# Mixture-of-experts decoder block: another load order from expert 16 on, projection inside experts 26 to 29, last expert in halves, last stage by token tile

### Which function is being tuned?

```python
# mixture of experts; each token goes to 4 of 32 experts
gu = xb @ w_up[e] + b_up[e]                  # 1024 -> 2048
x_glu, x_lin = jnp.split(gu, 2, axis=-1)
x_glu = jnp.minimum(x_glu, SWIGLU_LIMIT)
x_lin = jnp.clip(x_lin, -SWIGLU_LIMIT, SWIGLU_LIMIT)
act = x_glu * jax.nn.sigmoid(SWIGLU_ALPHA * x_glu) * (x_lin + 1.0)
y = act @ w_down[e] + b_down[e]              # 1024 -> 1024
x = x + moe_ffn(...)                         # y weighted by the gate of each token
# input embedding and last norm
h = rms_norm(x, ple_norm[i])
x = x + jax.nn.sigmoid(h @ ple_gate_w[i]) * (p[i] @ ple_proj_w[i])
return rms_norm(x, final_norm)
```

### Which lines change?

From expert 16 on the loads are in the order up, down of the same expert, and the switch is made with a stretch in which up and down units alternate. The last unit of up weights of expert 31 comes in two rows, each with its own semaphore. The projection `p @ ple_proj_w` moves from the last expert into experts 26 to 29, a quarter of its columns each, ahead of the last up unit, and its result is kept where its weights were. The last expert has functions of its own: the activation is multiplied, transposed and copied in two halves, the result of expert 30 is combined ahead of the last up unit and ahead of the down product, and VectorE instead of ScalarE copies the result. The last stage transposes, scales and splits each token tile by itself, and the passes over the column tiles and ScalarE's sigmoids and squares are in another order. Lines that only rename a variable, and the path for an expert with more than 64 tokens, which these inputs do not take, are left out below.

```diff
@@ -97,9 +97,9 @@
...
-FINAL_BANK = [4, 5, 6, 7, 1]
-PROJ = [(0, 0), (0, 1), (1, 0), (1, 1)]
-EARLY_LOADS = 22
+FINAL_BANK = [6, 7, 4, 5, 0]
+EARLY_LOADS = 16
+PROJ_FIRST, PROJ_PARTS = 26, 4
...
-        ple_proj = up_ring[:, 5:6, :].rearrange("p a (b c) -> p (a b) c", b=TT)
+        ple_w = b_rest[:, :].rearrange("p (c n) -> p c n", c=2)
+        ple_proj = b_rest[:, :].rearrange("p (a n) -> p a n", a=TT)
         ple_sig = up_ring[:, 8:9, :].rearrange("p a (b c) -> p (a b) c", b=TT)
         final_out = up_ring[:, 9:10, :].rearrange("p a (b c) -> p (a b) c", b=TT)
         final_gain = work[:, 0:1024]
...
+
+        def final_columns(a, k):
+
+            return ps[:, 2 * a + k // 4, P * (k % 4):P * (k % 4 + 1)]
 
...
                 load_up(0, c, 0)
             for c in range(HI_SLOT // 2, TEMP_SLOT // 2):
                 load_up(1, c - UP_UNITS, 1)
-            def refill_up(q, j, e):
-
-                for c in range(UP_UNITS):
+            def refill_up(q, j, e, units=range(UP_UNITS)):
+
+                for c in units:
                     sp.wait_ge(up_used, UP_UNITS * (q - 2) + c + 1)
                     load_up(j, c, e)
 
-            def refill_down(q, e):
-
-                for c in range(DOWN_UNITS):
+            def refill_down(q, e, units=range(DOWN_UNITS)):
+
+                for c in units:
                     sp.wait_ge(down_used, DOWN_UNITS * (q - 1) + c + 1)
                     load_down(c, e)
+
+            def load_last_rows(j, e):
+
+                c = UP_UNITS - 1
+                rows = expert_w_up[0, e].rearrange("(c p r) n -> p c r n", p=P, r=UP_ROWS)
+                for r in range(UP_ROWS):
+                    landed = last_row_loaded if r == 0 else up_loaded[UP_UNITS * j + c]
+                    sp.dma_start(up_ring[:, 2 * (UP_UNITS * j + c) + r, :], rows[:, c, r, :]).then_inc(landed, 16)
 
             def load_gate():
 
@@ -527,11 +547,25 @@
             sp.wait_ge(b_parts_ready, 1)
             sp.dma_start(b_rest[:, :].rearrange("p (c n) -> p c n", c=2),
                          ple_proj_w[0].rearrange("(c p) n -> p c n", p=P)).then_inc(ple_proj_loaded, 16)
-            refill_down(EARLY_LOADS - 1, EARLY_LOADS - 1)
-            with sp.Fori(EARLY_LOADS // 2, N_EXP // 2) as i:
+            e = EARLY_LOADS
+            refill_up(e, 0, e)
+            refill_down(e - 1, e - 1)
+            for c in range(DOWN_UNITS):
+                refill_up(e + 1, 1, e + 1, [c])
+                refill_down(e, e, [c])
+            refill_up(e + 1, 1, e + 1, range(DOWN_UNITS, UP_UNITS))
+            refill_down(e + 1, e + 1)
+            with sp.Fori(EARLY_LOADS // 2 + 1, N_EXP // 2 - 1) as i:
                 for j in range(2):
                     refill_up(2 * i + j, j, 2 * i + j)
                     refill_down(2 * i + j, 2 * i + j)
+            e = N_EXP - 2
+            refill_up(e, 0, e)
+            refill_down(e, e)
+            refill_up(e + 1, 1, e + 1, range(UP_UNITS - 1))
+            sp.wait_ge(up_used, UP_UNITS * e)
+            load_last_rows(1, e + 1)
+            refill_down(e + 1, e + 1)
             sp.wait_ge(flag_ready, 1)
             overflow = sp.value_load(flag[0:1, 0:1], min_val=0, max_val=1)
             with sp.If(overflow < 1):
...
+            def copy_projection(part):
+
+                n = D // PROJ_PARTS
+                act.wait_ge(ple_proj_done, part + 1)
+                nc.scalar.activation(ple_proj[:, :, n * part:n * (part + 1)],
+                                     ps[:, GATHER, :].rearrange("p (a n) -> p a n", a=TT), ACT.Copy
+                                     ).then_inc(ple_proj_ready, 1)
+
+            def expert(q, part=None):
+
+                if part is not None:
+                    copy_projection(part)
                 act.wait_ge(glu_ready, q + 1)
                 wait_past(act, prod_ready, 2 * q)
                 nc.scalar.activation(sig, glu, ACT.Sigmoid, scale=ALPHA).then_inc(sig_ready, 1)
-                if not last:
-                    copy_picked(q + 1)
...
+            def last_expert(q):
+
+                act.wait_ge(glu_ready, q + 1)
+                act.wait_ge(prod_ready, 2 * q)
+                nc.scalar.activation(sig, glu, ACT.Sigmoid, scale=ALPHA).then_inc(sig_ready, 1)
+                act.wait_ge(down_used, DOWN_UNITS * q)
+                for half in range(2):
+                    act.wait_ge(actT_half_done, half + 1)
+                    nc.scalar.activation(actT[:, 2 * half:2 * half + 2, :, :].rearrange("p m g s -> p (m g s)"),
+                                         ps[:, (ACTT, GATHER)[half], 0:2 * P], ACT.Copy
+                                         ).then_inc(actT_half_ready, 1)
+                copy_weights(q)
 
...
                 for j in range(2):
                     expert(2 * i + j)
+            for part in range(PROJ_PARTS):
+                expert(PROJ_FIRST + part, part)
             expert(N_EXP - 2)
             with act.If(overflow < 1):
-                copy_projection()
-                expert(N_EXP - 1, last=True)
+                last_expert(N_EXP - 1)
             with act.If(overflow > 0):
                 expert(N_EXP - 1)
                 with act.Fori(N_EXP // 2, ROUNDS * N_EXP // 2) as i:
                     for j in range(2):
                         expert(2 * i + j)
-                copy_projection()
-                split_gate(0)
-
-            split_gate(1)
-            split_gate(2)
+
+            for m in range(4):
+                split_gate(m)
             act.wait_ge(x_final, 1)
             act.dma_start(final_gain, on_all(final_norm)).then_inc(gain_loaded, 16)
-            act.wait_ge(xsT_done, 3)
-            scale_high(0, ROW["ple_norm"], h_hi)
-            split_gate(3)
+            act.wait_ge(xfT_done, 2)
+            for k in range(KT):
+                gain = ROW["ple_norm"] + k
+                nc.scalar.activation(h_hi[:, k, P:2 * P], final_columns(1, k), ACT.Copy,
+                                     scale=prm[:, gain:gain + 1]).then_inc(xf_hi_ready[1], 1)
             for a in range(TT):
                 act.wait_ge(x_final, a + 1)
                 square_sum(a)
...
             gate_sigmoid(0)
             gate_sigmoid(1)
             tile_squares(0)
+            gate_sigmoid(2)
             tile_squares(1)
             nc.scalar.activation(small[:, 34:35], eps, ACT.Sigmoid)
-            gate_sigmoid(2)
+            gate_sigmoid(3)
             tile_squares(2)
-            gate_sigmoid(3)
+            gate_sigmoid(4)
             tile_squares(3)
-            gate_sigmoid(4)
             nc.scalar.activation(small[:, 34:35], eps, ACT.Sqrt)
             tile_squares(4)
 
...
+            def last_expert(q, e):
+
+                expert_weights(q, e)
+                add_result(q - 1, 0)
+                gated_product(q)
+                for h in range(2):
+                    rows = slice(2 * h, 2 * h + 2)
+                    nc.vector.tensor_tensor(act_cols[:, :, rows],
+                                            lin.rearrange("p (c r) -> p c r", r=DOWN_ROWS)[:, :, rows],
+                                            sig.rearrange("p (c r) -> p c r", r=DOWN_ROWS)[:, :, rows],
+                                            ALU.mult).then_inc(act_half_ready, 1)
+                add_result(q - 1, 1)
+                dve.wait_ge(down_used, DOWN_UNITS * (q + 1))
+                nc.vector.tensor_copy(y_sb, ps[:, Y, :]).then_inc(y_ready, 1)
 
             for q in range(2):
                 expert(q, q, q)
...
-            scale_low(3, 0, ROW["ple_norm"], h_hi)
-            low_parts(3, 0, ROW["ple_norm"])
-            for m in range(2):
+            def final_low_parts(a):
+
+                for k in range(KT):
+                    gain = ROW["ple_norm"] + k
+                    dve.wait_ge(xf_hi_ready[a], k + 1)
+                    nc.vector.scalar_tensor_tensor(
+                        out=h_lo[:, k, P * a:P * (a + 1)], in0=final_columns(a, k),
+                        scalar=prm[:, gain:gain + 1], in1=h_hi[:, k, P * a:P * (a + 1)].bitcast(F32),
+                        op0=ALU.mult, op1=ALU.subtract).then_inc(xf_lo_ready[a], 1)
+
+            dve.wait_ge(xfT_done, 1)
+            for k in range(KT):
+                gain = ROW["ple_norm"] + k
+                nc.vector.tensor_scalar(h_hi[:, k, 0:P], final_columns(0, k), prm[:, gain:gain + 1], None,
+                                        ALU.mult).then_inc(xf_hi_ready[0], 1)
+            final_low_parts(0)
+            for m in range(4):
                 split_gate(m)
             dve.wait_ge(rms_ready, 2)
             nc.vector.reciprocal(rstd, rms).then_inc(rstd_ready, 1)
-            for m in range(2, 4):
-                split_gate(m)
+            final_low_parts(1)
 
             def gated_x(i):
 
@@ -1328,7 +1408,7 @@
                                                    scalar=frstd[:, a:a + 1], in1=final_gain[:, cols],
```

(181 more changed lines are left out.)

23 lines of the change are left out of this document (4 added, 19 removed).

### What does the profiler show before the change?

How to read it: one execution, slowest core, us unless ns; L and a number is a source line. 1 busy time by engine, 2 the same in 40 slices (tenths; PEclk the granted TensorE clock), 3 DMA queues, 4 the chain that set the end, 5 groups by cost and what they waited for, 6 DMA issues and landing times.

```text
span 1185.3 us, 14625 instructions
## 1 busy us (share of the span) xinstructions
PE 1115.4 (94%) x5831; PEld 534.1 (45%) x5831; DVE 441.0 (37%) x718; ACT 241.5 (20%) x323; POOL 10.5 (1%) x29
## 2 busy tenths in 40 slices
PE   8999999899999999999999999999999999999975
PEld 8999998433333333333333333333333333333335
DVE  5999895723322222222222222222222222222054
ACT  5455453211111111111111111111111111111154
POOL 2000000000000000000000000000000000000000
PEclk9999999999999999999999999999999999999998
DMA  9864569999999999999999999999999999999930
GB/s 307 301 209 157 189 249 321 371 414 430 424 431 427 430 429 428 430 426 430 427 430 428 430 429 428 429 427 399 429 429 429 428 430 427 430 426 430 424 156 35
DMA packets 58408, 447.52 MB, mean 378 GB/s; under 512 B 4115, under 2 KB 26891, under 8 KB 33707
## 3 DMA queue, kind: packets, MB, share of 16 engines
q1 hardware_dynamic: 57236, 443.65, 90.6%
q0 software_dynamic: 672, 1.99, 0.5%
q10 hardware_dynamic: 471, 1.47, 0.4%
HBM read 446.05 MB, written 1.05 MB: 377 GB/s over the span
## 4 chain that ended last, share of the span: by engine, by line
PE 50%; DMA 37%; DVE 8%; ACT 3%; issue 1%; SPq 1%; DVEq 0%; ACTq 0%
DMA down_ring<-in_expert_w_down_dram 27%; PE ps L1616 16%; PE ps L1657 15%; DMA up_ring<-in_expert_w_up_dram 9%; PE ps L1439 6%; PE ps L1449 3%; PE ps L1670 1%; DVE work L1264 1%; PE ps L1523 1%; PE ps L1753 1%; DVE w_lo L421 1%; DVE work L1260 1%; PE ps L1647 1%; DVE work L1256 1%; ACT hT L797 1%
## 5 line engine op out<-in xcount | busy, mean ns | idle before, releaser
L1616 PE MATMUL ps<-up_ring,hT 128*64 128x512 f32 x2048 | 447.8, 593 | 8.1 <-DMA up_ring<-in_expert_w_up_dram 7.2
L1616 PEld LDWEIGHTS ps<-up_ring,hT 128*64 128x64 f32 x2048 | 153.3, 137 | 296.1 <-issue 279.8
L1657 PE MATMUL ps<-down_ring,hT 128*64 128x512 f32 x1024 | 243.6, 619 | 30.9 <-DMA down_ring<-in_expert_w_down_dram 24.5
L1256 DVE TENSOR_SCALAR work<-ps 128x512 f32<-128x512 f32 x32 | 22.1, 691 | 505.8 <-PE ps L1629 505.8
L1657 PEld LDWEIGHTS ps<-down_ring,hT 128*64 128x64 f32 x1024 | 72.2, 141 | 178.3 <-issue 150.5
L1239 DVE TENSOR_TENSOR x_sb<-x_sb,ps 128x1024 f32<-128x1024 f32 x64 | 77.7, 1214 | 169.0 <-PE ps L1670 163.6
L792 ACT ACTIVATE work<-work 128x512 f32<-128x512 f32 x32 | 20.2, 630 | 439.7 <-DVE work L1256 439.6
L640 ACT ACTIVATE w_hi<-up_ring 128x2048 fp32r<-128x2048 f32 x31 | 59.2, 1914 | 78.4 <-PE ps L1449 42.1
L1439 PE MATMUL ps<-h_hi,w_hi 128*128 128x256 f32 x304 | 74.2, 284 | 0.0
L1439 PE MATMUL ps<-h_lo,w_hi 128*128 128x256 f32 x304 | 73.7, 283 | 0.0
L421 DVE TENSOR_TENSOR w_lo<-up_ring,w_hi 128x2048 fp32r<-128x2048 f32 x32 | 72.9, 2283 | 2.0 <-ACT w_hi L640 1.0
(11 more groups left out here) (252 smaller groups left out, 822.9 us busy)
## 6 DMA issues: line engine op xcount, KB each, us to landing
up_ring<-in_expert_w_up_dram SPq DMA_DIRECT2D x128, 2048.0 KB, 26.9
down_ring<-in_expert_w_down_dram SPq DMA_DIRECT2D x64, 2048.0 KB, 21.8
up_ring<-in_w_in_dram SPq DMA_DIRECT2D x21, 1024.0 KB, 5.4
up_ring<-in_branch_w_dram SPq DMA_DIRECT2D x6, 1024.0 KB, 5.2
up_ring<-in_w_out_dram SPq DMA_DIRECT2D x4, 1024.0 KB, 6.0
up_ring<-in_ple_gate_w_dram SPq DMA_DIRECT2D x4, 1024.0 KB, 27.0
x_sb<-in_x_dram SPq DMA_DIRECT2D x2, 512.0 KB, 3.9
up_ring<-in_w_in_dram SPq DMA_DIRECT2D x2, 512.0 KB, 6.3
```

The costliest lines, as they stand in the source:

```text
L1256: nc.vector.tensor_scalar(glu, ps[:, GLU, :], LIMIT, None, ALU.min).then_inc(glu_ready, 1)
L1616: last = nc.tensor.matmul(ps[64 * g:64 * g + 64, GLU + part, :], xe[:, j, k % 4, k // 4, :], w[:, D * part + 512 * g:D * part + 512 * (g + ...
L1657: last = nc.tensor.matmul(ps[64 * g:64 * g + 64, Y, :], actT[:, r, c, :], down_units[:, c, D * r + 512 * g:D * r + 512 * (g + 1)], start=( ...
```

### What were the times without the change?

| | |
|---|---|
| median of 3 executions | 1192.67 us (1188.74 to 1195.56) |
| profiled execution: its time, its span | 1187.05 us, 1185.3 us |
| TensorE busy, granted clock | 94% of the span, 0.988 |
| VectorE, ScalarE busy | 37%, 20% |
| chain that ended last | TensorE 50%, DMA 37%, VectorE 8%, ScalarE 3% |
| DMA rate over the span; in 850 to 1090 us | 377 GB/s; 428 GB/s |
| down weights start, experts 2, 3, 4 (chain) | 298.33, 325.49, 352.65 us |
| last up unit of experts 28 and 30 starts (chain) | 1029.45, 1088.17 us |
| up units in 935 to 1186 us: longest wait of TensorE for one | 1.2 us |

### What was expected?

Landing of expert weights at full DMA rate (428 GB/s, 29.4 us per expert) paces the run up to expert 30, then TensorE with its helpers; 2 + 8.3 + 6.5 = 16.8 us off 1192.67 gives 1176 us, range 1169 to 1184 us.

### What happened to the run time?

The changed kernel took 1176.74 us (median of 4, 1175.67 to 1180.06), the kernel before 1192.66 us (median of 4). The profiled execution took 1176.20 us with a span of 1174.5 us; that of before had a span of 1185.3 us. So the two traces lie 10.8 us apart and the medians 15.9 us. In a second comparison, with 21 executions of the kernel before (median 1188.91 us), the changed kernel took 1178.44 us: 10.5 us less, ratio 0.9889 (0.9848 to 0.9929).

The account below looks back on a forecast made before the run.

Parts of the forecast that it names:

- Step 1: Load order at the switch: alternating units put another load between down loads into one buffer; everything later lands 2 us sooner.
- Step 2: Last expert: projection pieces leave (7.7 us), halves save some 0.6 us, combination of expert 30 stays; together 8.3 us off.
- The halves: Last expert, between the end of the bias matmul and down: halves save some 0.6 us of 4.6 us.
- the combination of expert 30: Last expert: this work moves but stays, with no saving of its own in the 8.3 us.
- The projection in experts 26 to 29: Quarters fall ahead of the last up unit, where TensorE waits about 1.2 us anyway; expert 30 takes back 0.7 us left over.
- Step 3: Last stage: gates start sooner (4 us) and the sigmoid of tile 2 moves ahead (some 2.5 us); together 6.5 us off.
- gates that start sooner: Last stage: gates start 2.9 us instead of 6.9 us after the addition to x begins; 4 us off.
- sigmoids and squares in a better order: Last stage: tile 2's sigmoid moves ahead of a square root and two table loads; some 2.5 us, VectorE's longer queue counted in.
- The strongest way to slower: Earlier switch: buffers come free too late, DMA idles 1.8 us in each of 15 experts, time 1203 us; slower 0.03.

### Why the size came out right, with the parts not all right

The stretches below are read from the profiled execution of each kernel; "the first pair" are the kernel before, with a span of 1185.3 us, and the changed kernel, with a span of 1174.5 us.

**What made it faster.** Two things: the last expert without the projection of the per-layer input, and the last stage that works by token tile. With the projection alone put back into the last expert the kernel took 1183.73 us, with the old last stage alone put back 1182.10 us, against 1178.44 us of the changed kernel in the same comparison: 5.3 and 3.7 us of the 10.5 us that were gained there. In the traces the projection is worth 6.9 us (39.9 instead of 33.0 us from the last up unit of expert 30 to the bias matmul of expert 31). The last stage took 36.7 us instead of 41.3 us in the first pair.

**Step 1, the load order: wrong.** The forecast took 2 us off, since between two down loads into one buffer another load would always lie, so that DMA would not run dry at the switch. With the new order alone in the old kernel the time was 1192.14 us, ratio 1.0018 (0.9994 to 1.0041), and the last up unit of expert 30 started 1.4 us later, 0.3 us of it from ahead of expert 8, where nothing had changed. The changed kernel was 1.4 us later at that unit too, 0.7 us of it from ahead of expert 8. DMA runs dry at the new switch too: 164 and 229 GB/s in 702 to 706 us, 2.2 us lost there, instead of the 2 us near 820 us. Another load did lie between, even four of them. What counted is when the buffer comes free: the down load of expert 17 could be issued only at 703.13 us, when TensorE had used the first down unit of expert 16. What was queued ahead of it ran out at about 702.8 us (164 GB/s over 2 us are 0.8 us of full rate), and the rate came back as if at about 704.9 us (229 GB/s over 2 us are 1.1 us of it), 1.8 us behind the issue. These two times are estimates that take the rate as full or nothing: in windows of 0.2 us there were 573 and 492 GB/s from 704.0 to 704.4 us, 0.9 us behind the issue, then 164 GB/s at most until 705.4 us. The forecast asked whether another load lies between, and not whether those loads last until the next one is issued and moves data at full rate. The Trainium skill, page "DMA: Bandwidth & Descriptors", section "Anatomy of one DMA — SWDGE (gpsimd) path", gives a DMA on that path a fixed cost of about 2.0 us beside its bytes, and says that it is mostly completion and not setup. The 1.8 us here lie ahead of the data and on SyncE's queue, so they are not that cost, and no run here shows it. With the switch spread over two experts the hole at 703 us closed and 1.7 us were lost at 730 to 742 us instead: no gain, 627.1 us from the first down unit of expert 8 to the last up unit of expert 30 against 626.8 us in the changed kernel and 626.1 us before. Whether any order has no such loss stays open.

**Step 2, the last expert: right, and the size nearly.** The forecast had 8.3 us, of them 7.7 for the projection. Measured from the last up unit of expert 30 to the first addition to x: 55.85 us before, 48.29 us after, 7.6 us. The projection was worth 6.9 us and not 7.7, since without it TensorE is early and waits 1.00 us for the third up unit of the last expert: here the work removed ahead of a landing gave back only what lay above the landing. The halves gave 0.65 us as forecast (4.60 to 3.95 us between the bias matmul and the down product); no run had them alone. The forecast put the combination of expert 30 at nothing, since it moves but stays, and so it was: it left the middle of the down product (1.06 us) and came back ahead of the last up unit (1.06 us). In four other traces of kernels with this last expert the stretch took 46.2 to 46.5 us, where the 32 matmuls of the down product ran at full clock (7.09 us instead of 8.78 us); against the two traces of the old form, 55.85 us both, that is 9.3 to 9.7 us. But in those two the first 16 matmuls of the down product ran at the lower clock as well (5.33 and 5.35 us for them), so the first pair of traces is the fairer comparison.

**The projection in experts 26 to 29 cost no more than thought.** In 960 to 1080 us DMA moved 428 GB/s, in the kernel before 429. With the projection put back into the last expert it took 626.7 us from the first down unit of expert 8 to the last up unit of expert 30, with it in experts 26 to 29 626.8 us.

**Step 3, the last stage: right in kind, too large.** The forecast had 6.5 us: 4 for gates that start sooner, 2.5 for sigmoids and squares in a better order. Measured 4.6 us in the first pair of traces, 5.6 us between the medians of four and of three traces. The gates started 3.9 us after the addition to x instead of 6.9 us, so 2.9 us and not 4. The other 1.7 us, of 2.5 forecast, are what is left for the order of sigmoids and squares, which no run had alone: the sigmoid of column tile 2 started 23.4 us after the addition instead of 28.9 us, but the end of the span followed it by 13.3 us instead of 12.4 us. What the gates lacked: the eight transposes of the first token tile started at 1140.22 us, 1.2 us behind the end of the addition that they need. They stand behind the code for an expert with more than 64 tokens, which TensorE has to jump over. In three other traces with the transposes at that place they started 1.4, 1.5 and 2.5 us behind it. With those transposes ahead of the jump they started at once (0.06 us), and a wait of about 2.5 us stood ahead of the gates. In the kernel before, a wait of 1.65 us for nothing that the profile shows stood behind the same jump, ahead of the gates. The Trainium skill, page "Advanced Engine Details and Errata", section "Control Flow Timing", puts a branch at about 51 ns, with a comparison at about 108 ns; a wait of 1.2 us is not that instruction alone, and what fills the rest the runs do not show.

**Why the total still fitted: in part luck.** The three misses (3.4, 0.7 and 1.9 us in the first pair of traces) all lie on one side: 16.8 us forecast, 10.8 us between the spans. The forecast was subtracted from 1192.67 us, a median of three executions, while the profiled execution of the same kernel had taken 1187.05 us; with 21 executions the median was 1188.91 us, and the gain 10.5 us. So the time of 1176 us is close to the measured 1176.74 us, but that nearness is in part luck: the parts of the forecast were too large by 6.0 us, and the median that they were taken from was 3.8 us above the median of 21. The executions of the kernel before run from 1184.98 to 1196.05 us. The changed kernel spreads too, 1174.12 to 1182.11 us: a second trace of it was 5.9 us longer than the first, 3.5 us of it ahead of expert 8, in code that the change does not touch, where the up product of the first expert took 15.65 us instead of 13.95 us at a granted clock of 0.66 in 225 to 230 us. The ratio of the forecast, 0.986, lies within both intervals, 0.9839 to 0.9908 and 0.9848 to 0.9929, and near their lower ends.

**The strongest way to slower** that the forecast named, an idle queue in each of the experts behind the switch, did not happen: 428 GB/s were held from 850 to 1050 us.

### What carries over to other kernels?

In this kernel, where DMA paces the run, each order of loads that was tried lost some 2 us at its switch (1.7 to 2.3 us), and a new order only moved the moment at which a buffer was not yet free; to see if such a change gains, follow one load past the switch, from the instruction that frees its buffer to its first data, and not only the loads that lie between. Work taken off an engine ahead of a landing counted only as far as it lay above the landing (6.9 us of 7.7). And when a forecast subtracts from a median of few executions, put the profiled execution's own time beside it: here they were 5.6 us apart, half of the gain measured with more executions. Two traces of one kernel are compared stretch by stretch, also in the stretches that the change does not touch.

### What was new about the hardware?

- TensorE's clock moved between executions of one and the same kernel. In one trace the granted clock was 0.78 and 0.88 in 1125 to 1135 us, and 32 matmuls took 8.78 us; in another it was 1.00 there (7.09 us), though the gaps ahead of these matmuls were the same (1.5 and 0.23 us), and 0.50 in 1145 to 1150 us, behind 2.95 us without work. The up product of the first expert took 13.95 us in the one and 15.65 us in the other, at 1.00 and 0.66 in 225 to 230 us. The Trainium skill, page "TensorE: Matmul & The Clock Gate", section "What's actually happening", has an idle TensorE at 1.2 GHz; the traces agree (0.50). These parts alone give 1.7 us in the first up product, 1.7 us the other way in the down product and some 3 us in the last stage, so small partial steps are better read in stretches of the trace than in the times.
- Behind the jump over the code that is not used TensorE started its transposes 1.2, 1.4, 1.5 and 2.5 us after their operands were there, in four traces; with the transposes ahead of the jump they started after 0.06 us, and about 2.5 us stood ahead of the gates behind it. That one trace shows that the wait belongs to this place in the code. That the jump itself makes it is likely and not shown, and what TensorE does in that time is not shown either.
